# Two-layer encoder with mixture of experts: expert weight slots are moved in pairs of 4 MB

## The chip, the cores and the metric

The kernel runs on one core of a Trainium2 chip. The metric is device time in microseconds (us) of one execution. The core has TensorE (PE) for matmuls, VectorE (DVE), ScalarE (ACT), GpSimd (POOL), SyncE (SP), which here issues all transfers, and 16 DMA engines that move data between the device's main memory (HBM) and the on-chip SBUF of 128 partitions. All numbers are float32.

## The reference

A sequence of 256 tokens of width 1024 passes two layers. Layer 0 has stick-breaking attention, layer 1 a sliding-window attention with shared keys and values; both are followed by a hierarchical mixture of experts. Each token picks one of 4 groups and 2 of the 8 experts of its group:

```python
y = zeros_like(xt)
for g in range(N_GROUPS):                       # 4 groups
    # e: 8 experts of the group, D = 1024, F = 512
    h = silu(einsum('td,edf->tef', xt, w_gate[g])) * einsum('td,edf->tef', xt, w_up[g])
    y = y + einsum('tef,efd->td', h * combine[:, g, :, None], w_down[g])
```

`combine` is zero for experts that a token did not pick. The weights of all 32 experts of both layers are read, 6 MB each, 403 MB in all, most of what the kernel moves.

## The kernel before

**Slots and ring.** All large weights stand in HBM as slots of 2 MB: 128 rows, one for each SBUF partition, of 16 KB. In SBUF there is a ring of 12 places of this size (`ring[:, b, :]`). An expert is three slots: `3e` is the first half of gate and up, `3e + 1` the second half, `3e + 2` the down projection. A group is 24 slots, a layer 96. `MOE_AT` (L85) gives the place of each slot; the order repeats after 12 slots, and even slots always stand at an even place with the next odd slot just behind.

**Queue order.** SP issues transfers in the order of the program. Each `load` (L444) waits on the semaphore `freed`, which GpSimd raises once for every slot that TensorE has used up (L516), and raises `landed[b]` by 16 when it has landed. Slot `s` of a layer needs the place of slot `s - 12`. The first 12 slots of a layer (its first lap) are loaded while attention of that layer runs, as attention's own weights and scratch areas give places back (for layer 1, `FREE_LAP`, L91, has the counts). From slot 12 on each load is a refill that waits for an expert's block of matmuls; so a layer has 84 refills. Between the two layers five slots of attention weights (`w_b`) go through the same ring. The first group of a layer is written out in SP's program, the others run in a loop.

**TensorE.** For each group the tokens are gathered (L1294). Then for each expert (L1334 on): `gate_up(e, 0)` and `gate_up(e, 1)` (L1306), each 16 matmuls (32 in the trace) on one slot; ScalarE and VectorE form silu(gate) x up; a transpose (L1346); and the down projection (L1356) on the third slot. Before each slot `wait_m` (L390) waits until it has landed. After experts 3 and 7 the outputs are added up (`combine`, L1282; the first of these sits in expert 4). In the last expert of each group three short blocks of matmuls that nobody reads (`keep_warm`, `warm`, L1102, three matmuls each, six in the trace) stand before the two gate/up blocks and before the down projection. After the last group of layer 0 the layer-1 attention starts; after that of layer 1 the final norm and the output (L1090, L493).

Of the kernel before, what the change touches and what calls it, by code (L numbers as in the profile page):

```python
# [28 lines left out]
P = 128  # L29
# [9 lines left out]
NG, NE = 4, 8  # L39
# [6 lines left out]
RING = 12  # L46
SLOT = 4096
SLOTS_GROUP = 3 * NE
N_A, N_B = 8, 5
# [35 lines left out]
MOE_AT = (2 * (10, 11, 0, 1, 2, 3, 4, 5, 8, 9, 6, 7), 2 * (8, 9, 6, 7, 10, 11, 0, 1, 4, 5, 2, 3))  # L85
# [5 lines left out]
FREE_LAP = (9, 10, 11, 12, 13, 13, 14, 15, 16, 16, 17, 18)  # L91


def bc(ap, axis, n):

    shape = list(ap.shape)
    assert shape[axis] == 1
    shape[axis] = n
    return ap.broadcast_to(shape)


def in_slots(w, cols):


    w = np.asarray(w)[..., cols]
    k = w.shape[-2] // P
    return np.moveaxis(w.reshape(w.shape[:-2] + (k, P, w.shape[-1])), -3, -2)
# [24 lines left out]
def expert_slots(gate, up, down):  # L132


    both = np.stack([in_slots(gate, slice(None)), in_slots(up, slice(None))], 3)
    both = both.reshape(NG, NE, P, 2, 2, KD // 2, FF).transpose(0, 1, 4, 2, 3, 5, 6)
    last = in_slots(down, slice(None)).reshape(NG, NE, 1, P, SLOT)
    both = both.reshape(NG, NE, 2, P, SLOT)
    return np.concatenate([both, last], 2).reshape(NG * SLOTS_GROUP, P, SLOT)


def small_parameters(a_norm, ffn_norm, kv_norm, b_norm, w_group, w_router, b_group, b_router, sinks):
# [35 lines left out]
def build(nc, x, small_in, w_a, w_moe0, w_b, w_moe1, final_norm, out):  # L178
    w_moe = (w_moe0, w_moe1)
    ctx = ExitStack()  # L180
    with ctx:
        def sb(name, shape, dt=F32):
            return ctx.enter_context(nc.sbuf_tensor(name, shape, dt))

        def sem(name):
            return ctx.enter_context(nc.semaphore(name))

        ring = sb("ring", [P, RING, SLOT])
# [100 lines left out]
        landed = [sem(f"landed{i}") for i in range(RING)]  # L289
        freed = sem("freed")  # L290
        x_in = [sem(f"x_in{t}") for t in range(T)]
        const_in = sem("const_in")
        params_in = sem("params_in")
        tri_in = sem("tri_in")
# [77 lines left out]

        PER = [[MOE_AT[l].count(b) for b in range(RING)] for l in range(2)]
        IN_A = [A_AT.count(b) for b in range(RING)]
        IN_B = [B_AT.count(b) for b in range(RING)]

        def slot(b):
            return ring[:, b, :]  # L380
# [4 lines left out]
        def wait_b(eng, i, its):  # L385

            b = B_AT[i]
            eng.wait_ge(landed[b], its * (16 * PER[0][b]) + 16 * (IN_A[b] + 1))

        def wait_m(eng, layer, s, its, lit):  # L390

            b = MOE_AT[layer][s]
            here = 16 * (IN_A[b] + layer * IN_B[b] + MOE_AT[layer][0:s].count(b) + 1)
            if layer == 0:
                eng.wait_ge(landed[b], lit * (16 * PER[0][b]) + here)
            else:
                eng.wait_ge(landed[b], its * (16 * PER[0][b]) + lit * (16 * PER[1][b]) + here)

# [13 lines left out]
        def passes(eng, layer, before, group, peel=False):  # L412

            def groups(first, r):
                with nc.Fori(first, NG, engines=[eng.engine], hint_back_edge=True) as g:
                    lit = g if r is None else eng.snap(r * NG + g)
                    group(g, eng.snap(lit + before), lit)

            if peel:
                group(0, before, 0)
                groups(1, None)
                eng.wait_ge(routed, layer + 1)
                n = eng.value_load(npass[0:1, layer:layer + 1], min_val=1, max_val=SEQ // CAP)
                with eng.If(n > 1):
                    with eng.Fori(1, n) as r:
                        groups(0, r)
                with eng.Else():
                    eng.nop()  # L430
                return n
            bound = eng.alloc_register(f"bound{layer}")
            eng.reg_mov(bound, 1)
            with nc.Fori(0, bound, engines=[eng.engine]) as r:
                groups(0, r)
                eng.wait_ge(routed, layer + 1)
                n = eng.value_load(npass[0:1, layer:layer + 1], min_val=1, max_val=SEQ // CAP)
                eng.reg_mov(bound, n)
            return n


        @block.sync
        def _(sp_):
            def load(b, src, its=0, used=0, n=SLOT):  # L444


                if isinstance(its, int):
                    if its * SLOTS_GROUP + used:
                        sp_.wait_ge(freed, its * SLOTS_GROUP + used)
                else:  # L450
                    sp_.wait_ge(freed, its * SLOTS_GROUP + used)
                sp_.dma_start(slot(b)[:, 0:n], src[:, 0:n]).then_inc(landed[b], 16)  # L452

            sp_.dma_start(h[:, 0, :], x[0, 0:P, :]).then_inc(x_in[0], 16)
            sp_.dma_start(par[:, 0:A_REST], small_in[:, 0:A_REST]).then_inc(const_in, 16)
            sp_.dma_start(h[:, 1, :], x[0, P:2 * P, :]).then_inc(x_in[1], 16)
            half = SLOT // 2
            sp_.dma_start(slot(0)[:, 0:half], w_a[0, :, 0:half]).then_inc(first_in, 16)
            sp_.dma_start(slot(0)[:, half:SLOT], w_a[0, :, half:SLOT]).then_inc(landed[0], 16)
            load(1, w_a[1])  # L460
            sp_.dma_start(tri, small_in[:, A_TRI:A_TRI + N_TRI]).then_inc(tri_in, 16)
            sp_.dma_start(par[:, A_REST:N_FIXED], small_in[:, A_REST:N_FIXED]).then_inc(params_in, 16)
            for i in range(2, N_A):
                load(A_AT[i], w_a[i])

            def load_group(layer, g, its, lit):

                for s in range(SLOTS_GROUP):
                    used = s + 1
                    if layer == 1:  # L470
                        used = FREE_LAP[s] if isinstance(lit, int) and s < RING else s + 1 + N_B + 1
                    src = w_moe[layer][bass.ds(g * SLOTS_GROUP + s, 1)].rearrange("a p n -> (a p) n")
                    load(MOE_AT[layer][s], src, its, used)

            def load_layer(layer, before):
                return passes(sp_, layer, before,
                              lambda g, its, lit: load_group(layer, g, its, lit), peel=True)

            n1 = load_layer(0, 0)
            its = sp_.snap(n1 * NG)  # L480
            for i in range(N_B):
                load(B_AT[i], w_b[i], its, MOE_AT[0].index(B_AT[i]) + 1, KD * 256 if i == 0 else SLOT)
                if i == 2:
                    sp_.wait_ge(freed, its * SLOTS_GROUP + MOE_AT[0].index(SCR_B + 1) + 1)
                    sp_.dma_start(angles_sinks, small_in[:, A_ROPE:N_SMALL]).then_inc(rope_in, 16)
            n2 = load_layer(1, its)
            sp_.wait_ge(freed, sp_.snap((n1 + n2) * NG) * SLOTS_GROUP + N_B + 1 + 1)
            sp_.dma_start(fgain, bc(final_norm.rearrange("(a n) -> a n", a=1), 0, P)
                          ).then_inc(fgain_in, 16)
            for i in range(2 * T):  # L490
                t, r = i // 2, slice(D // 2 * (i % 2), D // 2 * (i % 2 + 1))
                sp_.wait_ge(out_done, i + 1)
                sp_.dma_start(out[0, P * t:P * (t + 1), r], h[:, t, r]).then_inc(stored, 16)  # L493
            sp_.wait_ge(stored, 16 * 2 * T)
# [3 lines left out]
        def _(pool):  # L498
# [40 lines left out]
            for l, gi in enumerate((1, 4)):  # L539
                nc.gpsimd.tensor_tensor(wr[:, l, :, :], wr[:, l, :, :],  # L540
                                        bc(gain[:, gi, :].unsqueeze(2), 2, NLOG), ALU.mult)
# [207 lines left out]
        def _(dve):  # L749
# [16 lines left out]
            def store_transposed(n, gains):  # L766

                for t in range(T):
                    dve.wait_ge(xt_psum, T * n + t + 1)
                    for gi, dst in gains:  # L770
                        src = ps[:, 2 * t + 1, :].rearrange("p (k q) -> p k q", k=4)
                        d = dst[:, 4:8, P * t:P * (t + 1)]
                        if gi is None:
                            last = V.tensor_copy(d, src)
                        else:
                            last = V.tensor_tensor(d, src, bc(gain[:, gi, 4:8].unsqueeze(2), 2, P), ALU.mult)
                    last.then_inc(xt_dve, 1)
# [736 lines left out]
```

## Time and profile before

| | us |
|---|---|
| median of 3 runs | 1128.93 |
| lowest, highest | 1127.11, 1131.37 |
| the profiled execution | 1130.43 |
| its span in the profile | 1128.6 |

| engine | busy us | share |
|---|---|---|
| PE (matmul) | 866.7 | 77% |
| PE weight load | 482.1 | 43% |
| DVE | 177.5 | 16% |
| ACT | 234.0 | 21% |
| POOL | 17.9 | 2% |
| DMA queue of SP, of 16 engines | | 91% |

The mean granted clock of TensorE is 0.914 of 2.4 GHz. The times of the trace count from the start of the span. "SPq" is SP's queue: a DMA issue of 0.33 us found room in the queue, one of 4 us had to wait for room. Over the whole span 432.8 MB cross in 31,278 packets, one packet for each row of a slot; the packets under 512 B are mostly the closing ones that raise a transfer's semaphore, 16 per transfer. Experts run from about 170 to 592 us (layer 0) and from about 700 to 1123 us (layer 1).

### The profile page before, as it was taken

To read this page: it belongs to the slowest core of one execution; us is meant where nothing else is said; L and a number is where in the kernel's file an instruction comes from. 1 tells how busy PE (TensorE), PEld (TensorE's weight loads), DVE (VectorE), ACT (ScalarE), POOL (GpSimd) and SP (SyncE) were. 2 spreads that over 40 slices of the span, in tenths; PEclk is the share of its full clock that TensorE was granted. 3 is DMA by queue.
4 is the path that set the end of the run, shared out by engine and by line. 5 is a ranking of instruction groups with operands and counts; after the bars stand their busy time and mean duration, and the time that the engine had idled before them with its cause. 6 is when DMAs were issued, how large, how long until landed. Compare 5 with 4: busy or idle time off the path is not lost.

```text
span 1128.6 us, 18471 instructions
## 1 busy us (share of the span) xinstructions
PE 866.7 (77%) x7850; PEld 482.1 (43%) x7850; DVE 177.5 (16%) x486; ACT 234.0 (21%) x545; POOL 17.9 (2%) x38
## 2 busy tenths in 40 slices
PE   8999998886657656775669999888567766686656
PEld 4688554453224323442335555445223432253223
DVE  1023231111001100110003523111000110011001
ACT  2066523121001200120002333213000210021001
POOL 0000000000000000000001100000000000000000
PEclk9999999998889988998899999999888987798878
DMA  9972278999999999999999945999999999999996
GB/s 377 429 300 76 82 291 330 427 429 428 428 429 428 428 429 429 428 430 428 427 427 427 425 163 206 410 428 428 429 428 429 429 429 430 428 428 428 428 427 264
DMA packets 31278, 432.80 MB, mean 383 GB/s; under 512 B 3472, under 2 KB 3728, under 8 KB 4880
## 3 DMA queue, kind: packets, MB, share of 16 engines
q1 hardware_dynamic: 31248, 432.38, 91.0%
q8 instruction: 22, 0.36, 0.1%
q14 instruction: 8, 0.07, 0.0%
HBM read 431.31 MB, written 1.05 MB: 383 GB/s over the span
## 4 chain that ended last, share of the span: by engine, by line
DMA 36%; PE 33%; SPq 25%; ACT 2%; DVE 2%; issue 2%; DVEq 0%; POOL 0%; POOLq 0%; ACTq 0%
DMA ring<-in_w_moe 35%; SPq L452 25%; PE ps L1306 6%; PE ps L1173 5%; PE ps L1158 5%; PE ps L1356 3%; PE ps L1133 2%; PE ps L1380 2%; PE ps L1294 2%; PE ps L1282 2%; PE ps L1253 1%; PE ps L1406 1%; PE ps L1443 1%; PE ps L1113 1%; PE ps L1214 1%
## 5 line engine op out<-in xcount | busy, mean ns | idle before, releaser
L1306 PE MATMUL ps<-ring,xT 128*32 128x256 f32 x4096 | 288.7, 434 | 145.6 <-DMA ring<-in_w_moe 135.4
L1306 PEld LDWEIGHTS ps<-ring,xT 128*32 128x32 f32 x4096 | 136.4, 122 | 288.4 <-DMA ring<-in_w_moe 177.4
L1356 PE MATMUL ps<-ring,hT 128*32 128x256 f32 x2048 | 147.6, 437 | 49.0 <-DMA ring<-in_w_moe 36.5
L1356 PEld LDWEIGHTS ps<-ring,hT 128*32 128x32 f32 x2048 | 73.6, 122 | 104.6 <-issue 57.4
L671 ACT ACTIVATE sil<-ps 128x128 f32<-128x128 f32 x64 | 17.7, 277 | 379.2 <-PE ps L1306 379.2
L965 DVE COPY oT<-ps 32x256 f32<-32x256 f32 x128 | 53.3, 417 | 265.1 <-PE ps L1356 264.2
L678 ACT ACTIVATE oT<-ps 32x256 f32<-32x256 f32 x128 | 48.1, 376 | 196.5 <-PE ps L1356 195.7
L960 DVE TENSOR_TENSOR sil<-sil,ps 128x128 f32<-128x128 f32 x64 | 18.4, 287 | 399.7 <-ACT sil L671 399.7
L1282 PE MATMUL ps<-oT 128*128 128x512 f32 x128 | 60.6, 617 | 8.5 <-DVE oT L965 8.5
L1294 PE MATMUL ps<-oT,h 128*128 128x256 f32 x256 | 58.9, 383 | 1.5 <-DVE oT L945 1.5
L1158 PE MATMUL ps<-ring,oT 128*128 128x512 f32 x128 | 56.9, 597 | 0.0
L1173 PE MATMUL ps<-xT,ring 128*128 128x256 f32 x256 | 56.9, 381 | 0.0
L1294 PEld LDWEIGHTS ps<-oT,h 128*128 128x128 f32 x256 | 46.2, 189 | 16.7 <-issue 6.2
L1346 PE MATMUL ps<-par,sil 128*128 128x128 f32 x64 | 21.2, 330 | 40.2 <-DVE sil L960 40.2
L1173 PEld LDWEIGHTS ps<-xT,ring 128*128 128x128 f32 x256 | 48.2, 190 | 7.5 <-issue 1.2
L662 ACT ACTIVATE xT<-ps,par 128x256 f32<-128x256 f32 x64 | 30.3, 473 | 72.0 <-PE ps L1294 72.0
L1102 PE MATMUL ps<-par 128*128 128x256 f32 x144 | 39.1, 409 | 2.9 <-ACT hT L674 2.9
L1282 PEld LDWEIGHTS ps<-oT 128*128 128x128 f32 x128 | 23.7, 196 | 40.4 <-issue 28.3
L1346 PEld LDWEIGHTS ps<-par,sil 128*128 128x128 f32 x64 | 9.1, 142 | 73.3 <-DVE sil L960 71.4
L1158 PEld LDWEIGHTS ps<-ring,oT 128*128 128x128 f32 x128 | 23.6, 190 | 27.4 <-issue 27.4
L1102 PEld LDWEIGHTS ps<-par 128*128 128x128 f32 x144 | 26.6, 199 | 15.3 <-issue 8.0
L674 ACT ACTIVATE hT<-ps 128x128 f32<-128x128 f32 x64 | 17.7, 277 | 71.2 <-PE ps L1346 71.2
(148 smaller groups left out, 518.5 us busy)
## 6 DMA issues: line engine op xcount, KB each, us to landing
ring<-in_w_moe SPq DMA_DIRECT2D x192, 2048.0 KB, 49.1
ring<-in_w_a SPq DMA_DIRECT2D x7, 2048.0 KB, 27.5
ring<-in_w_b SPq DMA_DIRECT2D x4, 2048.0 KB, 41.9
ring<-in_w_a SPq DMA_DIRECT2D x2, 1024.0 KB, 8.9
h<-in_x SPq DMA_DIRECT2D x2, 512.0 KB, 4.6
ring<-in_w_b SPq DMA_DIRECT2D x1, 1024.0 KB, 41.9
out<-h SPq DMA_DIRECT2D x4, 256.0 KB, 2.1
ring<-in_final_norm SPq DMA_DIRECT2D x1, 512.0 KB, 39.8
```

What stands on the lines that cost most here:

```text
L452: sp_.dma_start(slot(b)[:, 0:n], src[:, 0:n]).then_inc(landed[b], 16)
L662: nc.scalar.activation(xg[:, k, :], ps[:, B_XG[k % 2], 0:NE * CAP], ACT.Copy, scale=gain[:, gi, k:k + 1]).then_inc(xg_done, 1)
L678: last = nc.scalar.activation(yq[r0:r0 + CAP, 256 * c:256 * (c + 1)], ps[CAP * c:CAP * (c + 1), B_Y, 0:256], ACT.Copy)
L965: last = V.tensor_copy(yq[r0:r0 + CAP, 256 * c:256 * (c + 1)], ps[CAP * c:CAP * (c + 1), B_Y, 0:256])
L1102: MM(ps[:, bank, 2 * P:4 * P], ident, par[:, 0:2 * P], start=True, stop=True)
L1158: last = MM(ps[:, WO_BANKS[layer][i], :], oT[:, m, P * t:P * (t + 1)], w[:, m, :], start=m == 0, stop=m == KD - 1)
L1173: last = MM(ps[:, m % 2, SEQ * j:SEQ * (j + 1)], w[:, k, c0:c0 + P], xT[:, k, :], start=k == 0, stop=k == KD - 1)
L1282: MM(acc[:, t, half, :], selT[:, q, t, :], yq[:, 512 * half:512 * (half + 1)], start=False, stop=False, skip_group_check=True).then_inc(su ...
L1294: last = MM(ps[:, B_XG[k % 2], 0:NE * CAP], h[:, t, P * k:P * (k + 1)], selg[:, t, :], start=t == 0, stop=t == T - 1)
L1306: last = MM(ps[CAP * j:CAP * (j + 1), B_GU, 0:2 * P].rearrange("p (u f) -> p u f", u=2), xg[:, kk, CAP * e:CAP * (e + 1)], w[:, :, k, P * ...
L1346: nc.tensor.transpose(ps[:, B_HT, 0:P], sil[:, b, :], ident).then_inc(ht_psum, 1)
L1356: last = MM(ps[CAP * c:CAP * (c + 1), B_Y, 0:256], hT[:, b, CAP * j:CAP * (j + 1)], w[:, j, 256 * c:256 * (c + 1)], start=j == 0, stop=j = ...
```

## The change

The expert slots are stored in HBM in pairs: two neighbouring slots of 2 MB become one block of 128 rows of 32 KB. `load_pair` moves both with one transfer of 4 MB to two neighbouring places of the ring. It waits until both places are free, so on the later one of the two counts, and raises one semaphore, `landed[b]` of the even place, once. TensorE waits for it before the even slot and not again before the odd one.

Two kinds of pairs still cross as two transfers of 2 MB, each with the wait that it had: in the written-out first group of each layer the pair (12, 13), the first refill (`REFILL`), and in every group the pair (22, 23) (`LAST`). For their first halves there are two new semaphores.

```diff
+REFILL, LAST = 12, 22
@@ expert_slots
-    return np.concatenate([both, last], 2).reshape(NG * SLOTS_GROUP, P, SLOT)
+    slots = np.concatenate([both, last], 2).reshape(NG * SLOTS_GROUP // 2, 2, P, SLOT)
+    return np.ascontiguousarray(slots.transpose(0, 2, 1, 3)).reshape(NG * SLOTS_GROUP // 2, P, 2 * SLOT)
@@ build
+        refill_lead = sem("refill_lead")
+        last_lead = sem("last_lead")
-        PER = [[MOE_AT[l].count(b) for b in range(RING)] for l in range(2)]
+        PER = [[MOE_AT[l][0::2].count(b) for b in range(RING)] for l in range(2)]
@@ wait_m
+            if s == LAST:
+                eng.wait_ge(last_lead, (lit if layer == 0 else its + lit) * 16 + 16)
+                return
+            if s % 2 and s != LAST + 1:
+                return
+            if s == REFILL:
+                eng.wait_ge(refill_lead, 16 * (layer + 1))
+            s -= s % 2
@@ block.sync
+            def load_pair(b, src, its, used, lead):
+                if lead is not None:
+                    wait_freed(its, used[0])
+                    sp_.dma_start(slot(b), src[:, 0:SLOT]).then_inc(lead, 16)
+                    wait_freed(its, used[1])
+                    sp_.dma_start(slot(b + 1), src[:, SLOT:2 * SLOT]).then_inc(landed[b], 16)
+                else:
+                    wait_freed(its, used[1])
+                    sp_.dma_start(ring[:, b:b + 2, :].rearrange("p b n -> p (b n)"), src
+                                  ).then_inc(landed[b], 16)
@@ load_group
-                for s in range(SLOTS_GROUP):
-                    used = s + 1
-                    if layer == 1:
-                        used = FREE_LAP[s] if isinstance(lit, int) and s < RING else s + 1 + N_B + 1
-                    src = w_moe[layer][bass.ds(g * SLOTS_GROUP + s, 1)].rearrange("a p n -> (a p) n")
-                    load(MOE_AT[layer][s], src, its, used)
+                first = isinstance(lit, int)
+                def used(s):
+                    if layer == 0:
+                        return s + 1
+                    return FREE_LAP[s] if first and s < RING else s + 1 + N_B + 1
+                for s in range(0, SLOTS_GROUP, 2):
+                    src = w_moe[layer][bass.ds((g * SLOTS_GROUP + s) // 2 if first else
+                                               g * (SLOTS_GROUP // 2) + s // 2, 1)].rearrange("a p n -> (a p) n")
+                    lead = last_lead if s == LAST else refill_lead if first and s == REFILL else None
+                    load_pair(MOE_AT[layer][s], src, its, (used(s), used(s + 1)), lead)
```

The order of the instructions shows the two places. First SP, layer 0: from the last attention weights (`in_w_a`) through the first group to the head of the loop, before. A row of 4096 elements is 16 KB.

```order
L452 DMA ring<-in_w_a 128x4096 x6
L452 DMA ring<-in_w_moe0 128x4096 [waits freed] x24
L417 UNCONDITIONAL_BRANCH
L417 BRANCH_PREFETCH_HINT
L417 ISA
L452 ISA [waits freed]
L452 DMA ring<-in_w_moe0 128x4096
```

The same place of the changed kernel:

```order
L469 DMA ring<-in_w_a 128x4096 x6
L481 DMA ring<-in_w_moe0 128x8192 [waits freed] x6
L476 DMA ring<-in_w_moe0 128x4096 [waits freed]
L478 DMA ring<-in_w_moe0 128x4096 [waits freed]
L481 DMA ring<-in_w_moe0 128x8192 [waits freed] x4
L476 DMA ring<-in_w_moe0 128x4096 [waits freed]
L478 DMA ring<-in_w_moe0 128x4096 [waits freed]
```

24 transfers became 14: six pairs of the first lap, slots 12 and 13 singly, four pairs, slots 22 and 23 singly.

Second TensorE, layer 0, the end of a group: from the down projection of expert 6 (L1356, slot 20, place 8) on through expert 7 (slots 21 at place 9, 22 at place 6, 23 at place 7), before. `xT` holds the gathered tokens, `hT` the transposed activations; L1102 is the warming block.

```order
L1356 MATMUL ps<-ring,hT 32x256 [waits y_dve,landed8,y_act,ht_done]
L1356 MATMUL ps<-ring,hT 32x256 x15
L1102 MATMUL ps<-par 128x256 x3
L1306 MATMUL ps<-ring,xT 32x256 [waits landed9]
L1306 MATMUL ps<-ring,xT 32x256 x15
L1102 MATMUL ps<-par 128x256 x3
L1306 MATMUL ps<-ring,xT 32x256 [waits landed6]
L1306 MATMUL ps<-ring,xT 32x256 x15
L1346 MATMUL ps<-par,sil 128x128 [waits hact_done]
```

The same place of the changed kernel, whose lines stand 36 further down (L1356 is L1392, L1306 is L1342, L1102 is L1138):

```order
L1392 MATMUL ps<-ring,hT 32x256 [waits y_dve,landed8,y_act,ht_done]
L1392 MATMUL ps<-ring,hT 32x256 x15
L1138 MATMUL ps<-par 128x256 x3
L1342 MATMUL ps<-ring,xT 32x256 x16
L1138 MATMUL ps<-par 128x256 x3
L401 ISA
L1342 MATMUL ps<-ring,xT 32x256 [waits last_lead]
L1342 MATMUL ps<-ring,xT 32x256 x15
L1382 MATMUL ps<-par,sil 128x128 [waits hact_done]
```

The wait for slot 21 (`landed9`) is gone: `landed8` now stands for slots 20 and 21 together, and the wait for it is ahead of expert 6's down projection. The next wait for data is that of slot 22, on its own semaphore. The matmuls are the same.

## Rows read from the trace of the kernel before

**Rows 1.** The page's chain that ended last, by line: share of the span.

```profile
DMA ring<-in_w_moe 35%; SPq L452 25%; PE ps L1306 6%; PE ps L1173 5%; PE ps L1158 5%; PE ps L1356 3%; PE ps L1133 2%; PE ps L1380 2%; PE ps L1294 2%; PE ps L1282 2%; PE ps L1253 1%; PE ps L1406 1%; PE ps L1443 1%; PE ps L1113 1%; PE ps L1214 1%
```

**Rows 2.** DMA view, 300 to 500 us: packets, and busy share of 16 engines.

```profile
DMA packets 5882, 85.67 MB, mean 428 GB/s; under 512 B 653, under 2 KB 653, under 8 KB 653
q1 hardware_dynamic: 5882, 85.67, 100.6%
```

**Rows 3.** Timeline, TensorE: start us, us, engine line op tiles xcount [idle before].

```profile
570.00 3.50 PE L1306 MATMUL ps<-ring,xT 128*32 128x256 f32 x32 [2.96 <-DMA ring<-in_w_moe]
...
574.99 1.93 PE L1356 MATMUL ps<-ring,hT 128*32 128x256 f32 x32 [0.43 <-ACT hT L674]
576.85 1.56 PE L1102 MATMUL ps<-par 128*128 128x256 f32 x6
579.78 1.93 PE L1306 MATMUL ps<-ring,xT 128*32 128x256 f32 x32 [1.37 <-DMA ring<-in_w_moe]
581.65 1.56 PE L1102 MATMUL ps<-par 128*128 128x256 f32 x6
584.68 1.93 PE L1306 MATMUL ps<-ring,xT 128*32 128x256 f32 x32 [1.48 <-DMA ring<-in_w_moe]
...
1111.03 1.93 PE L1306 MATMUL ps<-ring,xT 128*32 128x256 f32 x32 [0.71 <-DMA ring<-in_w_moe]
```

**Rows 4.** Timeline, TensorE, all places full: gate/up blocks of two experts.

```profile
189.66 3.64 PE L1306 MATMUL ps<-ring,xT 128*32 128x256 f32 x64
...
196.46 3.64 PE L1306 MATMUL ps<-ring,xT 128*32 128x256 f32 x64
```

**Rows 5.** Windows: from:to, length, TensorE busy (count), granted clock, DMA share, GB/s.

```profile
552.40:555.30 2.90, 0.00 (x0) 1.00 1.01 427
555.30:558.20 2.90, 2.88 (x32) 0.65 1.00 424
690.00:700.00 10.00, 8.37 (x60) 1.00 0.00 0
1088.60:1091.40 2.80, 0.00 (x0) 1.00 1.03 439
1091.50:1105.00 13.50, 10.63 (x97) 0.52 1.00 427
```

**Rows 6.** Chain that ended last, 575 to 600 us: start us, us, what.

```profile
535.33 49.31 DMA ring<-in_w_moe
...
584.68 1.98 PE ps L1306 x32
```

**Rows 7.** DMA view, 16 to 18 us: packets, and busy share of 16 engines.

```profile
DMA packets 287, 0.87 MB, mean 437 GB/s; under 512 B 39, under 2 KB 39, under 8 KB 270
q1 hardware_dynamic: 287, 0.87, 108.0%
```

**Rows 8.** SP's issues: slots 13, 15 (layer 0); 11, 13, 15 (layer 1).

```profile
179.00 0.33 SPq L452 DMA_DIRECT2D ring<-in_w_moe  x1
...
184.88 0.33 SPq L452 DMA_DIRECT2D ring<-in_w_moe  x1
...
680.94 0.33 SPq L452 DMA_DIRECT2D ring<-in_w_moe  x1
...
705.64 0.33 SPq L452 DMA_DIRECT2D ring<-in_w_moe  x1
...
711.52 0.33 SPq L452 DMA_DIRECT2D ring<-in_w_moe  x1
```

**Rows 9.** DMA view of those issues (680.94 left out): count, KB, us to landing.

```profile
ring<-in_w_moe SPq DMA_DIRECT2D x1, 2048.0 KB, 8.2
...
ring<-in_w_moe SPq DMA_DIRECT2D x1, 2048.0 KB, 12.6
...
ring<-in_w_moe SPq DMA_DIRECT2D x1, 2048.0 KB, 7.9
...
ring<-in_w_moe SPq DMA_DIRECT2D x1, 2048.0 KB, 12.8
```

More of the change, by code:

```diff
@@ L443, in _, with wait_freed @@
         def _(sp_):
-            def load(b, src, its=0, used=0, n=SLOT):
+            def wait_freed(its, used):
                 if isinstance(its, int):
@@ L451, in load @@
                     sp_.wait_ge(freed, its * SLOTS_GROUP + used)
+            def load(b, src, its=0, used=0, n=SLOT):
+                wait_freed(its, used)
                 sp_.dma_start(slot(b)[:, 0:n], src[:, 0:n]).then_inc(landed[b], 16)
+            def load_pair(b, src, its, used, lead):
[8 more added lines that the diff above has]
+                                  ).then_inc(landed[b], 16)
             sp_.dma_start(h[:, 0, :], x[0, 0:P, :]).then_inc(x_in[0], 16)
```

## The prediction

> **What bounds the kernel now.** I read the chain that ended last, then the DMA rate of the long stretches, then the points where the transfer stream starts again and where it ends, because a stream that runs without a gap is changed only by its rate and at its two ends.
>
> The chain gives 35% to transfers of expert weights and 25% to SP's issuing line, which is the same stream seen from the queue [rows 1]. From 300 to 500 us the 16 DMA engines are busy all the time (100.6%) at 428 GB/s [rows 2]. Slots cross 4.89 us apart: blocks that wait for data start at 570.00, 579.78 and 584.68 us, two slots and one slot apart [rows 3]. TensorE needs less: while all twelve places are full, an expert of three slots costs 196.46 - 189.66 = 6.80 us, 2.27 us per slot [rows 4]. So each expert phase is: wait for the first place to come free, 84 refills at the transfer rate, then what TensorE does after the last landings. In front of both phases attention is bound by TensorE, and the transfer queue stands empty there (share 0.00 from 690 to 700 us, [rows 5]). Where a stream ends, the chain goes from a landing to the gate/up block at 584.68 us (slot 22, second half of the last expert) and stays on TensorE from there [rows 6]; the second layer does the same at 1111.03 us [rows 3].
>
> **Rate of the stream: gain.** Per layer 84 slots are refills. Two of them (12, 13) and two in each of four groups (22, 23) still cross alone, so 74 slots cross as 37 pairs; 74 pairs in both layers. Their bytes are the same; what may go is what a packet costs beside its bytes. I take this from two stretches with packets of different size [rows 2, 7]. In 300 to 500 us, 5882 packets and 85.67 MB take 200 x 16 x 1.006 = 3219 us of engine time. In 16 to 18 us, mostly rows of 2 and 3 KB, 287 packets and 0.87 MB take 2 x 16 x 1.08 = 34.6 us. With a fixed cost r per packet and a cost per byte, the two give r = 8.2 ns (5882 r + 85.67 b = 3219 us and 287 r + 0.87 b = 34.6 us; about 1 ns either way from the rounding of 0.87). A pair in one transfer has 8 rows per engine in place of 16, and one closing packet in place of two: 9 packets less, 74 ns, and for 74 pairs 5.5 us. From below the gain is 0: the trace has no row above 16 KB, and one of 32 KB may cross as two packets, or the fixed part may already lie beside the other rows of an engine (the shares above 100% say that records overlap a little). I take 5.0 us, near the upper end, as both stretches fit one fixed cost.
>
> [...]
>
> **Refill: small loss.** Slots 12 and 13 are issued as before (13 at 179.00 us in the first layer). The pair (14, 15) is issued when slot 3 is used up, not slot 2: where slot 15 was issued, 184.88 us, and 711.52 in the second layer [rows 8]. A 2 MB transfer issued on an empty queue landed 8.2 and 7.9 us later (179.00, 705.64) [rows 9], so about 3.1 us beside its own 4.9; the pair lands 3.1 + 9.8 = 12.9 us after its issue. Slot 15 landed 12.6 and 12.8 us after the same issue [rows 9]. That is 0.1 to 0.3 us lost, and up to 1 us if the half-microsecond that the stream lost here between slots 13 and 15 comes again; I take 0.6 per layer, 1.2 in all. After it TensorE is far ahead. The first laps cost nothing. Pairs that wait for their second place go into an empty queue long before use: in the second layer slot 11 was issued at 680.94 us; as a pair (10, 11) would land near 694, before the stream of refills moves again after 700 [rows 5, 8] and some 25 us before TensorE takes slot 10.
>
> **Middle of a phase: nothing.** A landed pair is used up in 2 x 2.27 to about 9 us (all at the low clock), while five other pairs, 49 us of transfers, stand in the queue; SP's issue never becomes late. At group ends 22 and 23 land singly, and TensorE has 9.8 us from there for the sums and the gather. A lag there only moves waiting time.
>
> **Tails: loss.** Pair (20, 21) lands when slot 21 did. Slot 20 is the down projection of expert 6, slot 21 the first half of expert 7. Before, with slot 20 there 4.89 us earlier, TensorE ran: down at 574.99, warming at 576.85, wait, gate/up at 579.78 (slot 21), warming at 581.65, wait, gate/up at 584.68 (slot 22) [rows 3]. Now all of it starts at 579.78: down 1.86, warming 1.56, gate/up 1.87, warming 1.56, in sum 6.85 us, ready at 586.63 in place of 584.68. From slot 22 on the chain is TensorE's own, so 1.95 us are lost per layer, 3.9 in both. (Slot 23 lands 4.9 us after 22 and is covered.) Nothing takes it back: in the first layer attention follows and is bound by TensorE; in the second the kernel ends.
>
> Besides, the clock. A wait of 2.9 us at 552.4 us was followed by a block at a granted 0.65, the wait of 2.8 us at 1088.6 by 13.5 us at 0.52, mostly the 1.2 GHz level [rows 5]; a block after such a wait took 3.50 us in place of 1.93 [rows 3]. With pairs the two waits of a pair join to one: a pair used at full clock leaves 9.8 - 5.3 = 4.5 us. So most pairs, and that before the tail among them, will begin at 1.2 GHz. The tail's burst then loses about 1.7 us per layer (3.50 - 1.93, and a little of the next block), 3.4 in both; it is 0 if the clock stands at 2.4 GHz, and up to 3.4 per layer if all 6.85 us run at 1.2. The singly landing slots before (579.78 and 584.68) had the full clock.
>
> [...]
>
> **Sum.** 1130.43 us (profiled execution: span 1128.60 and 1.8 around it) - 5.0 + 1.2 + 3.9 + 3.4 = 1133.9. That execution is 1.5 above the median of 1128.93, so I predict 1132.4, given as 1132.5: 0.3% slower.
>
> **Rivals.** Half a percent, 5.6 us, is about what a measurement of this kernel can tell from no change.
> - A, forecast: terms as above. Own range 1129.5 to 1134.6 (gain 3 to 5.5, clock 1 to 4 us). Chance 0.5.
> - B, the long row saves nothing (two packets, or overlap): 1132.5 + 5 = 1137.5; with one tail at full clock 1135.8. For it: no row above 16 KB in the trace. Against it: one fixed cost fits small and large packets. Chance 0.15. It is slower.
> - C, slower by the clock in the tails: the 1.2 GHz level holds for the whole of 6.85 us in both, as it held for 13.5 us from 1091.5 [rows 5]. Price 2 x 1.7 more: 1135.9. It decides once a tail has more than about 5 us at 1.2 GHz. Chance 0.17.
> - D, faster: each long row runs nearer to the fastest stretches and the tails keep the clock: gain 8 to 10, no 3.4: 1132.5 - 3.4 - 5 = 1124, down to 1122. Chance 0.17. The shares above 100% allow it; the fit does not ask for it.
> - E, every DMA has a fixed cost of its own in the stream. An idle queue shows 3.1 us beside the bytes; 74 of these would be 229 us less, near 900. Against it: in the stream landings are 4.89 us apart, which is the time of the bytes. Chance 0.01. [...]
>
> Faster by over 0.5% (below 1123.3): E, half of D, and a little for a rate that I have not seen: 0.13. Slower by over 0.5% (above 1134.6): B, C and nothing of A: 0.32. Same: 0.55. The range for 8 in 10 is 1124.5 to 1138.
>
> **What would show it.** The rate: TensorE's starts after waits for data 9.72 us apart in the middle of a group, not 9.79, and DMA at 431 GB/s, not 428; equal values mean B. Packets: 86 merged pairs, first laps included, times 144, so 12,400 fewer than the 31,278 of before. The refill: an issue of 4 MB near 184.9 us, and the stream no more than 1 us late after it. The tail: from the landing of pair (20, 21) on, down, warming, gate/up, warming without a gap, and the block of slot 22 not released by DMA any more; its distance to that landing is 6.85 us at full clock, 8.5 with a slow start, over 10 in C. The mean granted clock, 0.914 before, should fall to about 0.87. I am wrong if the stream stops anywhere in a phase, if the rate falls with the longer rows, or if slot 22's block still starts at its landing.

## The result

| | before | changed |
|---|---|---|
| median, us | 1131.42 (10 runs) | 1134.3 (10 runs) |
| lowest, highest | 1127.11, 1131.81 | 1131.16, 1135.98 |
| profiled execution, its span | 1130.43, 1128.6 | 1131.59, 1129.3 |

The ratio to before is 1.0035, 95% interval 1.0022 to 1.0047: about 4 us slower. It is not the quotient of the two medians, which lie 2.9 us apart (1.0025). The ranges overlap by 0.65 us, but the interval leaves 1 out. The forecast was 1132.5 us, 0.3% slower than the 1128.93 us known then.

The profile's page of the changed kernel: the granted clock in 40 slices, the packets, and the chain by engine and by line.

```profile
PEclk9999999998788968897889999999886988798788
...
DMA packets 18891, 432.76 MB, mean 383 GB/s; under 512 B 2096, under 2 KB 2352, under 8 KB 3504
...
PE 54%; DMA 31%; another core or an unknown queue 6%; ACT 3%; DVE 2%; issue 1%; DVEq 0%; SPq 0%; POOL 0%; POOLq 0%; ACTq 0%
DMA ring<-in_w_moe 31%; PE ps L1342 13%; PE ps L1392 9%; PE ps L1330 5%; PE ps L1209 5%; PE ps L1194 5%; PE ps L1138 4%; PE ps L1318 3%; PE ps L1416 2%; PE ps L1169 2%; PE ps L1382 1%; DVE sil L996 1%; ACT sil L707 1%; ACT xT L698 1%
```

The packets fell from 31,278 by 12,387; 12,400 were forecast. SP's issuing has left the chain (25% in [rows 1], 0% now), and the time is not shorter for it. The waits of "another core or an unknown queue" are ones that the profile can't name; in the chain they stand directly ahead of blocks that wait for a landed pair (571.18 to 574.46 us, for instance), so they are waits for transfers. From such a wait the chain goes back along TensorE instead of along the transfers, so a good part of TensorE's larger share (33% before, 54% now) comes from how the chain is followed. I read nothing from the shares here; the times of the blocks and of the landings decide.

The rate of the stream, the same stretch as [rows 2]:

```profile
DMA packets 3264, 86.51 MB, mean 433 GB/s; under 512 B 368, under 2 KB 368, under 8 KB 368
...
q1 hardware_dynamic: 3264, 86.51, 100.6%
```

5882 packets became 3264, and 85.67 MB in 200 us became 86.51: 433 GB/s in place of 428. So a row of 32 KB is one packet (3264 less 368 small ones is 2896 packets for 86.51 MB, 29.9 KB each, with the slots that still cross alone in between). The landings of two pairs in a row are 9.71 us apart; two single slots take 9.79. The blocks that wait for such pairs show it too:

```profile
312.06 3.50 PE L1392 MATMUL ps<-ring,hT 128*32 128x256 f32 x32 [2.22 <-DMA ring<-in_w_moe]
...
321.77 2.99 PE L1342 MATMUL ps<-ring,xT 128*32 128x256 f32 x32 [4.37 <-DMA ring<-in_w_moe]
...
331.49 3.66 PE L1342 MATMUL ps<-ring,xT 128*32 128x256 f32 x64 [1.79 <-DMA ring<-in_w_moe]
```

The refill, in SP's queue (start, us of the issue), slots 12, 13, the pair (14, 15), and slot 12 of layer 1:

```profile
170.01 0.33 SPq L476 DMA_DIRECT2D ring<-in_w_moe  x1
...
176.16 0.33 SPq L478 DMA_DIRECT2D ring<-in_w_moe  x1
...
182.04 0.33 SPq L481 DMA_DIRECT2D ring<-in_w_moe  x1
...
697.45 0.33 SPq L476 DMA_DIRECT2D ring<-in_w_moe  x1
```

The DMA view of the third of them (count, KB, us to landing):

```profile
ring<-in_w_moe SPq DMA_DIRECT2D x1, 4096.0 KB, 13.2
```

The pair is issued 12.03 us behind slot 12; slot 15 before was issued 184.88 - 172.85 = 12.03 behind it [rows 8]. So the pair stands where slot 15 stood, as forecast.

The tails on TensorE, the counterpart of [rows 3], layer 0 and layer 1 (L1392 is the down projection, L1138 warming, L1342 gate/up):

```profile
574.60 3.21 PE L1392 MATMUL ps<-ring,hT 128*32 128x256 f32 x32 [3.41 <-DMA ring<-in_w_moe]
577.74 1.92 PE L1138 MATMUL ps<-par 128*128 128x256 f32 x6
579.59 1.93 PE L1342 MATMUL ps<-ring,xT 128*32 128x256 f32 x32
581.46 1.56 PE L1138 MATMUL ps<-par 128*128 128x256 f32 x6
582.95 1.93 PE L1342 MATMUL ps<-ring,xT 128*32 128x256 f32 x32
...
1102.12 3.64 PE L1392 MATMUL ps<-ring,hT 128*32 128x256 f32 x32 [5.11 <-DMA ring<-in_w_moe]
1105.69 2.47 PE L1138 MATMUL ps<-par 128*128 128x256 f32 x6
1108.10 1.93 PE L1342 MATMUL ps<-ring,xT 128*32 128x256 f32 x32
1109.96 1.56 PE L1138 MATMUL ps<-par 128*128 128x256 f32 x6
1111.45 1.93 PE L1342 MATMUL ps<-ring,xT 128*32 128x256 f32 x32
```

In place of wait, block, wait, block there is one wait (3.41 and 5.11 us) and then five blocks without a gap. Slot 22's block (582.95, 1111.45) has no wait in front of it. When had its data landed? SP's issues of the pair (20, 21) and of slot 22 of that group, and the time from each to its landing:

```profile
521.94 0.33 SPq L481 DMA_DIRECT2D ring<-in_w_moe  x1
...
529.84 0.33 SPq L476 DMA_DIRECT2D ring<-in_w_moe  x1
```

```profile
ring<-in_w_moe SPq DMA_DIRECT2D x1, 4096.0 KB, 52.5
...
ring<-in_w_moe SPq DMA_DIRECT2D x1, 2048.0 KB, 49.5
```

The pair landed at 574.4, slot 22 at 579.3 us; its block began 3.6 us later. In layer 1 the same reading gives 1106.9 and 4.6 us. Before, the block began 0.04 us after the landing [rows 6]. Windows around the wait and the first blocks of both tails (from:to, length, TensorE busy, granted clock, DMA share, GB/s):

```profile
571.20:574.40 3.20, 0.00 (x0) 1.00 0.92 394
574.50:577.90 3.40, 3.30 (x33) 0.59 1.03 439
1097.10:1102.00 4.90, 0.00 (x0) 0.87 0.96 411
1102.10:1107.20 5.10, 5.08 (x36) 0.50 1.03 440
```

The blocks behind the wait run at 0.59 and 0.50 of full speed: 3.21 and 3.64 us for a down projection that takes 1.93. The trace gives the clock as a share of full speed and in no GHz; what the prediction and the expectations call 1.2 GHz is this 0.50, and their 2.4 GHz is 1.00.

A slow start alone does not make slot 22's block late. In layer 1 of the kernel before, slot 20's block ran at the low clock too, and slot 22's block (1111.03 us, [rows 3]) still had to wait for its data:

```profile
1101.55 3.64 PE L1356 MATMUL ps<-ring,hT 128*32 128x256 f32 x32 [0.37 <-ACT hT L674]
```

There slot 20 had landed at 1101.20 us and slot 22 at 1110.98, 9.8 us later; in the changed kernel 4.9 us lie between the landing of the pair and that of slot 22.

**Where the time went.** The start of the kernel differs between executions: slot 12 was issued at 172.85 us before and at 170.01 in the changed one, with the same matmuls ahead of it. From 9 to 15 us and from 158 to 165 us the granted clock was 0.72 and 0.76 before, and 1.00 in both windows of the changed kernel (clock, DMA share and GB/s are the last three numbers of a row; first before, then changed):

```profile
9.00:15.00 6.00, 4.58 (x14) 3.05 (x15) 2.04 (x3) 1.83 (x7) 0.55 (x1) 0.72 1.03 436
158.00:165.00 7.00, 6.71 (x31) 3.61 (x31) 4.33 (x37) 1.69 (x3) 0.18 (x2) 0.76 0.63 239
...
9.00:15.00 6.00, 5.95 (x20) 3.22 (x21) 1.29 (x2) 1.73 (x7) 0.00 (x0) 1.00 1.01 433
158.00:165.00 7.00, 4.50 (x19) 2.21 (x17) 4.99 (x36) 1.93 (x4) 0.18 (x1) 1.00 0.69 300
```

I take this for scatter between executions and not for a part of the change: kernels of the experiments with the same first laps in pairs issued slot 12 between 171.3 and 173.5 us. So I compare stretches: from the issue of slot 12 to the start of slot 22's block in the last group, in both layers. Before, these issues were:

```profile
172.85 0.33 SPq L452 DMA_DIRECT2D ring<-in_w_moe  x1
...
699.49 0.33 SPq L452 DMA_DIRECT2D ring<-in_w_moe  x1
```

| us | layer 0 | layer 1 | sum | against before |
|---|---|---|---|---|
| before | 584.68 - 172.85 = 411.83 | 1111.03 - 699.49 = 411.54 | 823.37 | |
| changed | 582.95 - 170.01 = 412.94 | 1111.45 - 697.45 = 414.00 | 826.94 | +3.6 |

Between them (from slot 22's block to the next layer's slot 12) it is 114.81 and 114.50 us. The +3.6 us are, by the landings (issue plus time to landing), in layer 0 and layer 1: stream from slot 15 to slot 22 -3.0 and -2.6, refill +0.6 and +0.5, slot 22's block +3.6 and +4.5.

### The profile page after: what moved, and what is told of

Read it like the earlier page. It is cut to its first block, busy times and chain, and to the rows that moved or that the text cites. A ratio compares the mean times of both kernels' runs of the same rounds, so it can differ in the third digit from the quotient of the medians.

```text
span 1129.3 us, 18163 instructions
## 1 busy us (share of the span) xinstructions
PE 866.0 (77%) x7850; PEld 488.9 (43%) x7850; DVE 177.5 (16%) x486; ACT 234.4 (21%) x545; POOL 18.0 (2%) x38
## 4 chain that ended last, share of the span: by engine, by line
PE 54%; DMA 31%; another core or an unknown queue 6%; ACT 3%; DVE 2%; issue 1%; DVEq 0%; SPq 0%; POOL 0%; POOLq 0%; ACTq 0%
DMA ring<-in_w_moe 31%; PE ps L1342 13%; PE ps L1392 9%; PE ps L1330 5%; PE ps L1209 5%; PE ps L1194 5%; PE ps L1138 4%; PE ps L1318 3%; PE ps L1416 2%; PE ps L1169 2%; PE ps L1382 1%; DVE sil L996 1%; ACT sil L707 1%; ACT xT L698 1%
## 5 line engine op out<-in xcount | busy, mean ns | idle before, releaser
L1342 PE MATMUL ps<-ring,xT 128*32 128x256 f32 x4096 | 282.6, 429 | 119.2 <-DMA ring<-in_w_moe 109.2
L1342 PEld LDWEIGHTS ps<-ring,xT 128*32 128x32 f32 x4096 | 143.8, 122 | 247.4 <-DMA ring<-in_w_moe 113.5
L1392 PE MATMUL ps<-ring,hT 128*32 128x256 f32 x2048 | 159.3, 464 | 75.7 <-DMA ring<-in_w_moe 61.8
L1392 PEld LDWEIGHTS ps<-ring,hT 128*32 128x32 f32 x2048 | 74.0, 129 | 140.2 <-issue 92.0
L1138 PE MATMUL ps<-par 128*128 128x256 f32 x144 | 41.3, 427 | 2.9 <-ACT hT L710 2.9
L1138 PEld LDWEIGHTS ps<-par 128*128 128x128 f32 x144 | 28.3, 211 | 17.1 <-issue 9.2
```

The lines of the kernel that those rows point to most:

```text
L1138: MM(ps[:, bank, 2 * P:4 * P], ident, par[:, 0:2 * P], start=True, stop=True)
L1342: last = MM(ps[CAP * j:CAP * (j + 1), B_GU, 0:2 * P].rearrange("p (u f) -> p u f", u=2), xg[:, kk, CAP * e:CAP * (e + 1)], w[:, :, k, P * ...
L1392: last = MM(ps[CAP * c:CAP * (c + 1), B_Y, 0:256], hT[:, b, CAP * j:CAP * (j + 1)], w[:, j, 256 * c:256 * (c + 1)], start=j == 0, stop=j = ...
```

## The experiments

All ratios are to the kernel before, run beside it on the same chip. The diffs are cut to the lines that decide; semaphores and waits that go with them are left out, and comments in them are mine. Every edit starts from the changed kernel. The stretches of the table above stand for all kernels behind the last experiment.

**Every slot alone, in the new layout (e1_all_single).** Does the layout in HBM matter, or only how the slots cross?

```diff
-REFILL, LAST = 12, 22
+SPLIT = (0, 2, 4, 6, 8, 10, 12, 14, 16, 18, 20, 22)
-lead = last_lead if s == LAST else refill_lead if first and s == REFILL else None
+lead = leads[s] if s in SPLIT else ...      # leads: a semaphore for each slot
```

> The paired layout in HBM stays (rows of 32 KB), but every slot crosses alone again, 2 MB with pieces of 16 KB, with its own wait and semaphore. Theory (the change is the longer packet, minus the two ends of each stream): this is the kernel before again, ratio 1.000 (0.998 to 1.002), landings 4.89 us apart, slot 22's block 0.4 us behind its landing. Rival (the layout itself changes the transfer rate, or the fewer waits of TensorE matter): the pitch of the landings is not 4.89, and a pitch of 4.86, for instance, would give 0.995.

Measured: 1129.82 us, ratio 0.9999 (0.9988 to 1.0009). 300 to 500 us, and slot 20's and slot 22's block at the end of layer 0:

```profile
DMA packets 5882, 85.66 MB, mean 428 GB/s; under 512 B 654, under 2 KB 654, under 8 KB 654
```

```profile
575.06 3.44 PE L1393 MATMUL ps<-ring,hT 128*32 128x256 f32 x32 [1.99 <-DMA ring<-in_w_moe]
...
584.77 1.93 PE L1343 MATMUL ps<-ring,xT 128*32 128x256 f32 x32 [1.29 <-DMA ring<-in_w_moe]
```

The rate is that of before, 428 GB/s, and so is the time. The layout by itself does nothing. On the fewer waits of TensorE this kernel says nothing, as every slot has its own wait again; the next one has the fewer waits and no gain. The tail repeats what layer 1 of the kernel before showed: slot 20's block ran at the low clock (3.44 us), and slot 22's still began after a wait of 1.29 us, 0.04 us behind its landing (the expectation had 0.4). With 4.9 us more from slot 20's landing to slot 22's, the slow start was absorbed.

**One transfer for two slots, but rows of 16 KB (e5_pair_16k_rows).** Is it the long row, or the smaller number of transfers?

```diff
-slots = np.concatenate([both, last], 2).reshape(NG * SLOTS_GROUP // 2, 2, P, SLOT)
-return np.ascontiguousarray(slots.transpose(0, 2, 1, 3)).reshape(...)
+return np.concatenate([both, last], 2).reshape(NG * SLOTS_GROUP, P, SLOT)
-src = w_moe[layer][bass.ds(... // 2 ..., 1)].rearrange("a p n -> (a p) n")
+src = w_moe[layer][bass.ds(g * SLOTS_GROUP + s, 2)].rearrange("a p n -> p a n")
```

> As the changed kernel (pairs of 4 MB, one issue, one semaphore, the same single slots), but the slots stand in HBM as before, so one transfer takes two rows of 16 KB for each partition. Theory (the stream is faster because a 32 KB row is one packet, so that its fixed cost of some 8 ns is paid once): the gain of 0.08 us per pair goes, landings of pairs 9.79 us apart, and the kernel is 5 us slower than the changed one: ratio to before 1.008 (1.006 to 1.010). Rival (fewer transfers and closing packets make the gain): 9.72 apart, ratio 1.0035.

Measured: 1139.21 us, ratio 1.0071 (1.0058 to 1.0084). 300 to 500 us:

```profile
DMA packets 5599, 85.72 MB, mean 429 GB/s; under 512 B 367, under 2 KB 367, under 8 KB 367
```

The small packets are as few as in the changed kernel (367), the large ones as many as before, and the rate is 429 GB/s; pairs land 9.79 us apart. So the gain comes from the long row, and halving the transfers (and TensorE's waits) was worth nothing measurable (429 against 428 GB/s) in this stream, which has transfers queued: the pairs issued from 260 to 292 us land 45 to 53 us later. This kernel has the costs of the change without its gain: 0.36% slower than the changed one, about 4 us where 5 were expected, within the intervals.

**Refill as a pair (e3_refill_pair).** Does the start of the stream go into the time?

```diff
-REFILL, LAST = 12, 22
+REFILL = -1
+SPLIT = (22,)
```

> As the changed kernel, but slots 12 and 13 of the first group cross as one pair too, issued when slot 1 is used up. Theory (the stream begins with that issue, nothing hides it): the pair lands 12.9 us after an issue at 176.2 us, 5 us later than slot 13 landed, and pair 14, 15 about 9.8 us after it, 4 us later than now; 4 us per layer, 8 in all: 1142, ratio 1.0105 (1.008 to 1.012). Rival (a late start is made good by the ring): 1.0035, as the changed kernel.

Measured: 1142.38 us, ratio 1.0116 (1.01 to 1.0131); 0.8%, 9 us, slower than the changed kernel, 8 expected. The issues of pair (12, 13) and pair (14, 15):

```profile
177.50 0.33 SPq L482 DMA_DIRECT2D ring<-in_w_moe  x1
...
183.38 0.33 SPq L482 DMA_DIRECT2D ring<-in_w_moe  x1
```

The stream starts at the first of these and not one slot's work (6.15 us) earlier. TensorE had slots 2 to 11 in the ring at that moment, and its first wait for data comes at 220.23 us:

```profile
220.23 3.66 PE L1343 MATMUL ps<-ring,xT 128*32 128x256 f32 x64 [1.92 <-DMA ring<-in_w_moe]
```

Still the kernel ends 9 us later: the late start was not made up, because the stream runs without a gap from there to its end (DMA share 1.00 from 181 to 584 us, and in layer 1 from 713 to 1116 us). Not all of the 9 us are the start. Counted from slot 1's work being done, slot 15 lands 3.9 us later than in the changed kernel in each layer, 7.8 in both, near the 8 expected; in this execution slot 22's blocks are another 1.2 us later behind their landings (4.7 and 4.7 us, against 3.6 and 4.6), by a longer stay at the low clock (down projection and warming block take 3.64 + 2.58 and 3.64 + 2.63 us, against 3.21 + 1.92 and 3.64 + 2.47).

**Slots 20 and 21 alone too (e2_end4_single).**

```diff
-REFILL, LAST = 12, 22
+REFILL = 12
+SPLIT = (20, 22)
```

> As the changed kernel, but slots 20 and 21 of each group also cross singly. Theory (tails lose by the landing of pair 20, 21): slot 22's block starts 0.4 us after its landing in both layers, which gives back 8.1 us; 8 of 74 pairs lose their 0.08 us. 1134.3 - 8.1 + 0.6 = 1126.8, against 1131.4 before: ratio 0.996 (0.994 to 0.998). Rival (the clock of the whole phase is what costs in the tails, since pair 18, 19 is still a pair): the blocks of slots 20 and 21 run at 1.2 GHz and slot 22's block stays 2 to 4 us late: 1.000.

Measured: 1126.41 us, ratio 0.9971 (0.996 to 0.9983). The tail of layer 0 from slot 21's block, and slot 22's block of layer 1:

```profile
576.27 1.93 PE L1343 MATMUL ps<-ring,xT 128*32 128x256 f32 x32 [1.21 <-DMA ring<-in_w_moe]
...
581.17 1.93 PE L1343 MATMUL ps<-ring,xT 128*32 128x256 f32 x32 [1.47 <-DMA ring<-in_w_moe]
...
1105.92 1.93 PE L1343 MATMUL ps<-ring,xT 128*32 128x256 f32 x32 [1.47 <-DMA ring<-in_w_moe]
```

Slot 22's block waits again, 1.47 us in both layers, and starts 0.04 us behind its landing. The rival fell: pair (18, 19) is still a pair, but in this execution its two blocks ran at full clock (3.66 us together, in both layers), and so did those of slots 20 to 22 (1.93 us each). Taking the first pair of the tail apart turns the change from 0.35% slower to 0.29% faster.

**Warming ahead of the pair (e4_warm_ahead).** How much of the tail is order, how much is clock?

```diff
 if e == NE - 1:
     warm(B_SEL, WARM_LAST[i])
+if e == NE - 2 and i == 2:
+    warm(B_SEL, 6)
```

> As the changed kernel, with six more warming matmuls (3.1 us at full clock) behind expert 6's transpose, ahead of the wait for pair 20, 21. Theory (of the tails' 8.1 us, 3.9 are work that stands in line and 4.2 the 1.2 GHz clock after the wait): the burst from the pair's landing runs at full clock, slot 22's block 1.9 to 2.4 us late instead of 3.6 and 4.6: 1134.3 - 4 = 1130.3, ratio 0.999 (0.997 to 1.001). Rival (the low clock comes from elsewhere, or the added matmuls stand in the way): 1.0035 or more.

Measured: 1129.22 us, ratio 0.9997 (0.9988 to 1.0007). In layer 0 the new warming block, slot 20's and slot 22's; then the windows of both tails from the pair's landing on:

```profile
573.29 2.86 PE L1139 MATMUL ps<-par 128*128 128x256 f32 x12 [0.37 <-ACT hT L711]
577.93 1.93 PE L1395 MATMUL ps<-ring,hT 128*32 128x256 f32 x32 [1.78 <-DMA ring<-in_w_moe]
...
584.64 1.93 PE L1343 MATMUL ps<-ring,xT 128*32 128x256 f32 x32
```

```profile
577.90:586.50 8.60, 8.57 (x108) 1.00 1.00 425
1103.80:1112.40 8.60, 8.55 (x108) 1.00 1.00 424
```

The clock is 1.00 and the burst from the down projection to slot 22's block is 584.64 - 577.93 = 6.71 us; in the changed kernel it was 8.35 and, in layer 1, 9.33. So about 6.7 us are work in line, 1.6 and 2.6 are clock. Slot 22's block is now 1.9 us behind its landing in both layers: 6.7 us of work against 4.9 us between the landings. The added fillers (the warming matmuls) cost nothing, as they stand in the wait.

**The same without warming around slot 21 (e7_ahead_no_mid).** If 6.7 us of work in 4.9 us are the trouble, less work must cure it.

```diff
-WARM_LAST = (3, 3, 3)
+WARM_LAST = (0, 0, 3)      # on top of the kernel above
```

> The changed kernel with six warming matmuls ahead of the wait for pair 20, 21 and without the two warming blocks around slot 21's block. Theory (the tail's burst of 6.7 us is longer than the 4.9 us between the landings): without the 3.1 us of warming the burst is 3.7 us, TensorE waits for slot 22 again and starts 0.4 us behind its landing, 8.1 us less than the changed kernel has: ratio 0.9965 (0.995 to 0.998). Rival (the warming blocks are needed here): after the wait of about 1.2 us slot 22's block runs at 1.2 GHz and loses 1.5 us per layer: 0.999.

Measured: 1127.0 us, ratio 0.9967 (0.9955 to 0.9979).

```profile
577.50 1.93 PE L1395 MATMUL ps<-ring,hT 128*32 128x256 f32 x32
579.25 1.91 PE L1343 MATMUL ps<-ring,xT 128*32 128x256 f32 x32
582.40 1.93 PE L1343 MATMUL ps<-ring,xT 128*32 128x256 f32 x32 [1.24 <-DMA ring<-in_w_moe]
```

The burst is 3.7 us, slot 22's block waits 1.24 us for its data and runs at full clock (1.93 us), in layer 1 as well. The rival fell. The pair (20, 21) is no harm in itself once the burst behind it is short; in the changed kernel that burst holds 3.1 us of fillers that were put there for slots that arrive singly, and starts at the low clock. No run takes out the middle fillers without the block ahead, so what that alone would do stays open.

**Last pair as a pair (e6_last_pair).**

```diff
-REFILL, LAST = 12, 22
+REFILL = 12
+SPLIT = ()
```

> As the changed kernel, but slots 22 and 23 cross as one pair too. Theory (in the changed kernel slot 22's block is late by TensorE's own work, so its early landing is hardly used): the last landing was at 583.9 and 1110.9 us, the block started at 583.0 and 1111.5; with the pair it starts 0.5 us after the last landing, 1.4 us later in layer 0 and not at all in layer 1, plus up to 1.7 us per layer when the added wait brings the 1.2 GHz clock; the down projection then follows without a wait. 8 more pairs gain 0.6 us. Ratio 1.004 to 1.006. Rival (slot 22 alone is what saves the tail): 4.9 us per layer, ratio 1.011.

Measured: 1136.05 us, ratio 1.0045 (1.0032 to 1.0057). Slot 20's and slot 22's block at the end of layer 0:

```profile
578.02 3.64 PE L1393 MATMUL ps<-ring,hT 128*32 128x256 f32 x32 [5.09 <-DMA ring<-in_w_moe]
...
587.65 1.93 PE L1343 MATMUL ps<-ring,xT 128*32 128x256 f32 x32 [1.13 <-DMA ring<-in_w_moe]
```

Slot 22's block now waits for the pair (22, 23), 1.13 us. That is only 0.1% later than the changed kernel, and the intervals overlap. The changed kernel's single last slots bought about 1 us over both layers, not 4.9 in each, because TensorE was not free when slot 22 landed.

**Both ends single, four slots each (e8_refill4_end4).** What the others point to.

```diff
-REFILL, LAST = 12, 22
+REFILL = (12, 14)          # a lead semaphore for each
+SPLIT = (20, 22)
```

> The changed kernel with both ends of a stream in single slots: 12 to 15 in the first group and 20 to 23 in every group. Theory: the tails as in the kernel before (8.1 us back), the stream no more held up behind slot 13 (0.5 us per layer back), 64 pairs left that gain 0.08 us each, 5.1 us: against before a ratio of 0.9955 (0.994 to 0.997), 0.5 to 1 us faster than with single ends at 20 to 23 alone. Rival (the refill costs nothing): the same as that kernel, 0.9971.

Measured: 1125.03 us, ratio 0.9945 (0.9932 to 0.9958), the fastest of all and faster than both kernels. Slot 22's block at the end of layer 0:

```profile
581.82 1.93 PE L1343 MATMUL ps<-ring,xT 128*32 128x256 f32 x32 [1.47 <-DMA ring<-in_w_moe]
```

Slot 22's block waits for data (1.47 us), and slot 14 is issued alone, 2.45 us ahead of slot 15. The gain over e2_end4_single is 0.26%, 2.9 us, more than the 0.5 to 1 us expected; the two were timed in different rounds, and their intervals leave room for 1 to 5 us. Their stretches differ by 1.8 us. Between slot 12's issue and slot 15's landing it is 2.3 us, of which 0.7 come from one late pair in layer 1 of e2_end4_single (26.0 us, where the other kernels with that pair and long rows have 25.2 to 25.6).

The measure of the table above, sum of both layers, from slot 12's issue to slot 22's block:

| kernel | layer 0 | layer 1 | sum | against before | ratio by time |
|---|---|---|---|---|---|
| before | 411.83 | 411.54 | 823.37 | | |
| changed | 412.94 | 414.00 | 826.94 | +3.6 | 1.0035 |
| e1_all_single | 411.31 | 411.22 | 822.53 | -0.8 | 0.9999 |
| e2_end4_single | 409.81 | 410.30 | 820.11 | -3.3 | 0.9971 |
| e4_warm_ahead | 411.46 | 411.47 | 822.93 | -0.4 | 0.9997 |
| e5_pair_16k_rows | 416.98 | 417.85 | 834.83 | +11.5 | 1.0071 |
| e6_last_pair | 414.19 | 414.04 | 828.23 | +4.9 | 1.0045 |
| e7_ahead_no_mid | 409.51 | 409.58 | 819.09 | -4.3 | 0.9967 |
| e8_refill4_end4 | 408.97 | 409.33 | 818.30 | -5.1 | 0.9945 |

(In e3_refill_pair slots 12 and 13 have one issue, so it has no such stretch.) One execution of each gives the order that the timing gives, except for e1_all_single and e4_warm_ahead, which neither tells apart. The exception in size is e5_pair_16k_rows, +11.5 by its one profiled execution and 8 us by the ratio; against the changed kernel it lost 1.3 us more at the refill, and its tails were 0.7 us longer, beside the 5.9 us of its slower stream.

## Why the prediction was right, point by point

**The bound: right.** Each expert phase is start of the stream, 84 refills, tail. e3_refill_pair made slot 15 land 3.9 us later in each layer and the kernel end 9 us later.

**Rate: right.** Forecast 5.0 us from a fixed cost of 8.2 ns per packet; the landings give 5.6 us between slot 15 and slot 22, 0.078 us for each of the 72 pairs there (0.074 from the fit). The fit rests on a window of only 2 us; the same window of the changed kernel (223 packets, 0.96 MB, 115.9%) with that kernel's rows of 300 to 500 us gives nearly the same, 7.3 ns. e1_all_single and e5_pair_16k_rows put it on the length of the row alone. In the two windows behind the waits of the tails the GB/s are 439 and 440, with a DMA share of 1.03; over 200 us it is 433. Rival B, that a long row is two packets or saves nothing, is out; so is E, a fixed cost for each transfer in the stream: e5_pair_16k_rows has the changed kernel's number of transfers and no gain. D's gain of 8 to 10 us did not come either, nor did it keep the clock.

**Refill: right in place, small in size.** 0.6 us per layer forecast, 0.6 and 0.5 by the two profiles. Over all profiled kernels that issue slot 12 alone, from slot 12's issue to slot 15's landing, it is 24.2 to 24.9 us where slots 14 and 15 are single (mean 24.5) and 25.2 to 26.0 where they are a pair with long rows (mean 25.4): rather 0.9.

**Tails: right in mechanism, 0.8 us too small.** Forecast 1.95 for order and 1.7 for the clock per layer, 7.3 in both; measured 3.6 and 4.5, 8.1 in both. e4_warm_ahead separates the two: 6.71 us of work in line against 6.85 forecast, and 1.6 and 2.6 us of clock against 1.7. The clock in layer 1 stayed low into the warming block (2.47 us in place of 1.56), toward rival C, but not over the whole burst. C's price was also worked out too low: if a block takes 3.50 us in place of 1.93, then 6.85 us of work all at the low clock would lose 5.6 us per layer, not 3.4. The longest burst of the changed kernel's two lost 2.6. That the cure works from both sides, by an earlier slot 20 (e2_end4_single) or by less work (e7_ahead_no_mid), shows that the burst's length against the time to slot 22's landing, 4.9 us behind a pair, is what decides.

**Sum.** -5.0 + 1.2 + 3.9 + 3.4 = +3.5 forecast; -5.6 + 1.1 + 8.1 = +3.6 in the profiles; +4 by the ratio. That the sum came out within 0.1 us is in part luck: the gain was 0.6 us larger than forecast and the tails cost 0.8 us more, and these two errors nearly cancel. In D the sum was wrong: 1132.5 - 3.4 - 5 is 1124.1 at a gain of 10, so its terms do not reach the 1122 that it names.

**Middle of a phase: right in time, wrong in the clock's amount.** The mean granted clock fell from 0.914 to 0.901, not to 0.87. No time followed from it: between slot 15 and slot 22 the landings are as far apart as the rate makes them (9.71 us per pair), so the low clock there lies in time that TensorE would have waited.

## What to carry to other kernels

In this kernel a stream of transfers that never runs dry could be changed only in its bytes per packet, its start and its end. Rows of 32 KB in place of 16 KB sped up the middle (433 against 428 GB/s), coarser landings lengthened the ends (by 1.1 us at the refills and 8.1 us in the tails); so take the long transfers in the middle and the short ones where the stream starts and where the last work hangs on it, and count the work that stands between the last landings, fillers included, against the time between them. When a landing is made coarser, look again at every filler that was sized for the finer one.

## What the runs showed that I had not expected

Fillers placed in a wait ahead of a burst removed 1.6 to 2.6 us of low clock per tail, while as many inside the burst took 3.1 us of TensorE and made slot 22's block 1.8 us later (e4_warm_ahead against e7_ahead_no_mid; the rest is absorbed in the wait): here their place mattered more than their number. And the number of transfers, 106 in place of 192, was worth nothing measurable in the stream (429 against 428 GB/s at equal rows), while some 8 ns for each packet, which at 16 KB takes about 0.61 us of an engine (200 x 16 us for 5229 large packets), were worth 0.5% of the kernel.
